# Expert outputs added to the tokens' rows in DRAM, unit by unit, in place of a gathered sum at the end

### Which function is being tuned?

```python
logits = einsum('nd,de->ne', t, router_w) + router_b
vals, idx = top_k(logits, 4)
wts = softmax(vals)
# rows sorted by expert; for every expert e and its rows:
hh = t[toks] @ w_up[e] + b_up[e]
glu = minimum(hh[:, :1024], 7); lin = clip(hh[:, 1024:], -7, 7)
y = (glu * sigmoid(1.702 * glu) * (lin + 1)) @ w_down[e] + b_down[e]
out = segment_sum(y * w[:, None], row_tok, num_segments=640)
x = layer_norm(ALPHA * x + gate2 * out, ln2_g, ln2_b)
```

### What was edited?

The buffer of all units' rows goes. In its place stands one buffer with the 640 tokens' rows and 32 spare rows, zeroed early on. ScalarE multiplies a unit's result by the rows' routing weights as it copies it out of PSUM, and GpSimd adds the 128 quarter rows to the tokens' rows in DRAM by one indirect DMA with an add. The weights of all units' rows are laid out in a table by small products at the start of the expert stage, which takes the place of two of five warm-up products; the loads of the first down-weights wait for it. Padding rows point to the spare rows, for reading and for adding. The combine stage loads the five tiles plainly, and TensorE adds each to the bias product by two products with the identity.

```diff
 (zero fill, in the attention stage)
-            sp.dma_start(v.d_y[MIN_UNITS * U:, :].rearrange("(p b) (q d) -> p (b q) d", p=P, q=4),
-                         yz.unsqueeze(1).to_broadcast([P, 4 * (MAX_UNITS - MIN_UNITS) * U // P, D // 4])
-                         ).then_inc(s["yz_out"], 16)
+            quarters = v.d_f.rearrange("t (c n) -> (t c) n", c=4)
+            sp.dma_start(quarters.rearrange("(p b) n -> p b n", p=P),
+                         yz.unsqueeze(1).to_broadcast([P, 4 * (TOK + U) // P, D // 4])).then_inc(s["yz_out"], 16)
+            sp.dma_start(v.d_u2[TOK:, :].rearrange("t (c n) -> (t c) n", c=4), yz).then_inc(s["yz_out"], 16)
...
 (router, GpSimd)
-            pool.tensor_tensor(hotm.rearrange("p t k u -> p t (k u)"), hotm.rearrange("p t k u -> p t (k u)"),
-                               v.const[:, C_TOK:C_TOK + NT].unsqueeze(2).to_broadcast([P, NT, TOPK * U]), ALU.mult
+            pool.tensor_tensor(hott, hotm, off_pad.unsqueeze(2).to_broadcast([P, NT, TOPK, U]), ALU.mult
+                               ).then_inc(s["rows_hot"], 1)
+            pool.tensor_tensor(v.hotw, hotm, v.wts.unsqueeze(3).to_broadcast([P, NT, TOPK, U]), ALU.mult
                                ).then_inc(s["rows_hot"], 1)
...
 (combine, SyncE)
+        sp.wait_ge(s["f_done"], 1)
+        for t in range(NT):
+            sp.dma_start(fs[:, t], v.d_f[t * P:(t + 1) * P, :]).then_inc(s["fs_in"][t], 16)
 (combine, GpSimd)
-        for t in range(NT):
-            if t >= BUF:
-                pool.wait_ge(s["yg_read"], t - BUF + 1)
-            for k in range(TOPK):
-                pool.indirect_dma_start(out=yg[:, (t % BUF) * TOPK + k], out_offset=None, in_=v.d_y,
-                                        in_offset=bass.IndirectOffsetOnAxis(ap=v.slot[:, t, k:k + 1], axis=0)
-                                        ).then_inc(s["yg_in"][t % BUF], 16)
 (combine, TensorE)
-            pe.wait_ge(s["dg_ready"], t + 1)
-            pe.wait_ge(s["yg_in"][t % BUF], 16 * TOPK * (t // BUF + 1))
-            for k in range(TOPK):
-                for c in range(2):
-                    ins = pe.matmul(S[2 * (t % 4) + c], dg[:, t, k, :],
-                                    yg[:, (t % BUF) * TOPK + k, c * 512:(c + 1) * 512],
-                                    start=False, stop=(k == TOPK - 1))
+            pe.wait_ge(s["fs_in"][t], FS_BASE[t] + 16)
+            for c in range(2):
+                ins = pe.matmul(S[2 * (t % 4) + c], v.ident, fs[:, t, c * 512:(c + 1) * 512], start=False, stop=True)
...
 (experts, SyncE, before the first down-weights)
+            sp.wait_ge(s["hot_acc"], 4)
 (experts, GpSimd)
+            def add_rows(b):
+                pool.tensor_copy(idx_y, v.table[:, bass.ds(b, 1)]).then_inc(s["idy_in"], 1)
+                pool.wait_ge(s["idy_in"], b + 1)
+                pool.sem_inc(s["idx_seen"], 1)
+                pool.indirect_dma_start(out=v.d_f.rearrange("t (c n) -> (t c) n", c=C4),
+                                        out_offset=bass.IndirectOffsetOnAxis(ap=idx_y, axis=0), in_=y, in_offset=None,
+                                        compute_op=ALU.add).then_inc(s["y_out"], 16)
+
             gather(0)
+            pool.wait_ge(s["xT_ready"], 1)
+            gather(1)
             total = cum(pool, 2 * NS, least=MIN_UNITS)
             with pool.Fori(0, total) as b:
-                pool.wait_ge(s["xT_ready"], b + 1)
-                gather(b + 1)
+                pool.wait_ge(s["xT_ready"], b + 2)
+                gather(b + 2)
+                pool.wait_ge(s["y_ready"], b + 2)
+                add_rows(b)
...
+            pool.wait_ge(s["y_out"], total * 16)
+            pool.sem_inc(s["f_done"], 1)
 (experts, ScalarE)
-                act.activation(y, Y[:, 0:256], ACT.Copy, scale=1.0 / SW_ALPHA).then_inc(s["y_ready"], 1)
-                act.wait_ge(s["y_ready"], b + 2)
-                for c in range(C4):
-                    act.dma_start(v.d_y[bass.ds(b * U, U), c * 256:(c + 1) * 256], y[c * U:(c + 1) * U, :]
-                                  ).then_inc(s["y_out"], 16)
+                act.activation(y, Y[:, 0:256], ACT.Copy, scale=wtab[:, b:b + 1] if isinstance(b, int)
+                               else wtab[:, bass.ds(b, 1)]).then_inc(s["y_ready"], 1)
+            gates(0)
+            rows_out(0)
+            with act.Fori(1, total) as b:
+                gates(b)
+                act.wait_ge(s["y_out"], b * 16)
+                rows_out(b)
 (experts, TensorE, ahead of the units)
-            for _ in range(5):
+            pe.wait_ge(s["rows_hot"], 2)
+            for t in range(NT):
+                for k in range(TOPK):
+                    ins = pe.matmul(S[5][k * U:(k + 1) * U, 0:HOT], v.hotw[:, t, k, :], v.hotd[:, t, k, :],
+                                    start=(t == 0), stop=(t == NT - 1))
+            ins.then_inc(s["hot_acc"], 1)
+            pe.wait_ge(s["wt_half"], 1)
+            pe.matmul(S[6][:, 0:HOT], v.rep, half_w, start=True, stop=True).then_inc(s["hot_acc"], 1)
+            for _ in range(3):
                 pe.matmul(S[7][:, :], v.ident, v.ident.unsqueeze(1).to_broadcast([P, 4, P]), start=True, stop=True)
```

More of the change, by code:

```diff
@@ L37 @@
 U = 32
+FS_BASE = [96, 96, 64, 256, 256]
 RUN_SIZES = ((4, 3), (2, 3), (1, 4))
@@ L62 @@
 C_PART = C_LEAST + NE
-NCONST = C_PART + (KMAX + 1) * NL
+C_PAD = C_PART + (KMAX + 1) * NL
+NCONST = C_PAD + 1
 assert NCONST <= BIAS_AT
@@ L97, in const_tables @@
     c[:, C_PART:C_PART + (KMAX + 1) * NL] = part.reshape(-1)
+    c[:, C_PAD] = 4 * (TOK + p % U) + p // U
     r = np.zeros((1 + DEC_B, NROWS), np.float32)
@@ L901, in _ @@
             sp.wait_ge(s["q_in"], 32)
-            sp.wait_ge(s["yz_out"], 16)
+            sp.wait_ge(s["yz_out"], 32)
             sp.wait_ge(s["C_out"], 16 * (1 + MH + 2))
@@ L1338, in stage_output_router @@
     dummy = v.cut(21580, 2, NE)
-    v.table = v.cut(2820, HOT + 1).bitcast(U32)
+    v.table = v.cut(2820, HOT + 2).bitcast(U32)
     v.order = v.cut(2960, NE).bitcast(I32)
@@ L1356, in stage_output_router @@
     rep1, rep, half = v.cut(small[17], NE), v.cut(small[18], P), v.cut(small[19], HOT)
-    quarter = v.cut(small[20], 2)
-    quarter_i, rk = v.cut(small[21], 1).bitcast(U32), v.cut(small[21] + 1, 1)
+    rk = v.cut(small[21] + 1, 1)
     need_sum, id_sum = v.cut(small[22], 1), v.cut(small[22] + 1, 1)
@@ L1364, in stage_output_router @@
     base = v.cut(11192, NT, TOPK, NE)
-    v.ohw = v.cut(2512, NT, NE)
+    v.ohw = v.cut(2432, NT, NE)
     topi = v.cut(21720, NT, 8).bitcast(U32)
-    v.slot = v.cut(2700, NT, TOPK).bitcast(U32)
+    slot = v.cut(22604, NT, TOPK).bitcast(U32)
     v.wts = v.cut(2720, NT, TOPK)
@@ L1372, in stage_output_router @@
     ohx = v.cut(11832, NT, TOPK, NE)
+    hott = v.cut(11192, NT, TOPK, U)
+    v.hotw, v.hotd, v.rep = v.cut(19384, NT, TOPK, U), hotd, rep
+    off_pad = v.cut(22440, NT, U)
     assert 21900 + (KMAX - 1) * NT * NE <= 22400
@@ L1477, in _ @@
                     pool.tensor_scalar(G[:, 2, 1], G[:, 2, 1], 1.0, None, ALU.add).then_inc(s["sc2_ready"], 1)
+            s["pool"](pool, pool.tensor_tensor(off_pad, v.const[:, C_TOK:C_TOK + NT].unsqueeze(2).to_broadcast([P, NT, U]),
+                                               iota[:, 0:U].unsqueeze(1).to_broadcast([P, NT, U]), ALU.subtract))
+            s["pool"](pool, pool.tensor_scalar(off_pad, off_pad, -float(TOK), None, ALU.add))
             pool.wait_ge(s["wts_ready"], NT)
@@ L1571, in _ @@
                 for k in range(TOPK):
-                    ins = pe.matmul(S[2][k * U:(k + 1) * U, 0:HOT], hotm[:, t, k, :], hotd[:, t, k, :],
+                    ins = pe.matmul(S[2][k * U:(k + 1) * U, 0:HOT], hott[:, t, k, :], hotd[:, t, k, :],
                                     start=(t == 0), stop=(t == NT - 1))
@@ L1650, in _ @@
             dve.memset(pack[:, :, :], 0.0)
[L1651 to L1654, removed]
+            link(dve.tensor_reduce(rep1, v.ident.rearrange("p (c r) -> p r c", c=4), AX.X, ALU.add))
             dve.tensor_copy(rep.rearrange("p (c r) -> p c r", c=4), rep1.unsqueeze(1).to_broadcast([P, 4, NE]))
@@ L1679, in _ @@
             off = v.const[:, C_PART:C_PART + KMAX * NL].rearrange("p (i g) -> p i g", i=KMAX)
-            mul = v.const[:, C_PART + KMAX * NL:NCONST].unsqueeze(1).to_broadcast([P, KMAX, NL])
+            mul = v.const[:, C_PART + KMAX * NL:C_PAD].unsqueeze(1).to_broadcast([P, KMAX, NL])
             link(dve.tensor_tensor(part_of, per[:, 0:NL].unsqueeze(1).to_broadcast([P, KMAX, NL]), mul, ALU.mult))
@@ L1722, in _ @@
             link(dve.tensor_reduce(slotf, base, AX.X, ALU.add))
-            link(dve.tensor_copy(v.slot, slotf))
-            dve.tensor_scalar(parts[:, 0], v.slot, U - 1, None, ALU.bitwise_and)
-            dve.tensor_scalar(parts[:, 1], v.slot, 5, None, ALU.logical_shift_right).then_inc(s["parts_ready"], 1)
+            link(dve.tensor_copy(slot, slotf))
+            dve.tensor_scalar(parts[:, 0], slot, U - 1, None, ALU.bitwise_and)
```

(64 more changed lines are left out.)

### What did one profiled run look like?

How to read it: one execution, slowest core, us unless ns; L and a number is a source line. 1 busy time by engine, 2 the same in 40 slices (tenths; PEclk the granted TensorE clock), 3 DMA queues, 4 the chain that set the end, 5 groups by cost and what they waited for, 6 DMA issues and landing times.

```text
span 1785.7 us, 52767 instructions
## 1 busy us (share of the span) xinstructions
PE 1648.2 (92%) x21069; PEld 975.6 (55%) x21070; DVE 715.3 (40%) x2226; ACT 342.1 (19%) x679; POOL 207.1 (12%) x276
## 2 busy tenths in 40 slices
PE   4999999799899967999899998998999999998997
PEld 1555447458676543555455554554555555554543
DVE  1441427527452674333233332332333333332327
ACT  0001212433011111222122221221222222221210
POOL 0000010110000311111111110110111111110126
PEclk9999999999898977999999998999999999999989
DMA  9625122750765269989988999899999989999995
GB/s 346 236 88 179 70 72 74 245 163 10 204 179 135 112 237 417 388 328 417 417 346 328 418 418 415 354 414 415 417 417 416 418 352 413 418 417 416 418 356 183
DMA packets 171070, 538.68 MB, mean 302 GB/s; under 512 B 25322, under 2 KB 75694, under 8 KB 138244
## 3 DMA queue, kind: packets, MB, share of 16 engines
q1 hardware_dynamic: 144592, 501.33, 72.5%
q0 software_dynamic: 7392, 22.81, 3.5%
q10 hardware_dynamic: 19028, 13.77, 2.5%
HBM read 502.56 MB, written 35.17 MB: 301 GB/s over the span
## 4 chain that ended last, share of the span: by engine, by line
PE 41%; DMA 15%; SPq 3%; DVE 1%; issue 0%; ACT 0%; ACTq 0%; POOLq 0%; POOL 0%; DVEq 0%
PE psum L1978 25%; DMA arena<-in_w_down 15%; PE psum L1986 13%; SPq L1886 2%; PE psum L1806 1%; SPq L1891 1%; PE psum L1790 1%; DMA arena<-d_u,arena 0%; PE psum L1797 0%; DVE arena L1843 0%; DVE arena L1835 0%; DVE arena L1837 0%; DVE arena L1832 0%; ACTq L1968 0%; DVE arena L1848 0%
## 5 line engine op out<-in xcount | busy, mean ns | idle before, releaser
L1978 PE MATMUL psum<-arena 128*32 128x320 f32 (+1 forms) x11904 | 670.4, 383 | 19.2 <-DMA arena<-in_w_up 17.6
L1978 PEld LDWEIGHTS psum<-arena 128*32 128x32 f32 x11904 | 391.9, 112 | 293.6 <-DMA arena<-in_w_up 21.2
L1986 PE MATMUL psum<-arena 128*32 128x256 f32 x5952 | 347.1, 384 | 15.0 <-DMA arena<-in_w_down 14.7
L2049 DVE STREAM_TRANSPOSE arena<-psum 128x320 f32<-128x320 f32 (+1 forms) x186 | 83.7, 450 | 574.0 <-PE psum L1978 574.0
L1986 PEld LDWEIGHTS psum<-arena 128*32 128x32 f32 x5952 | 185.3, 111 | 153.9 <-DVE arena L2059 22.1
L1961 ACT ACT_TABLE_LOAD x93 | 119.3, 1283 | 243.8 <-issue 224.8
L1961 ACT ACTIVATE arena<-arena 128x160 f32<-128x160 f32 (+1 forms) x186 | 57.8, 310 | 358.7 <-DVE arena L2053 358.7
L428 PE MATMUL psum<-arena 128*128 128x512 f32 (+1 forms) x320 | 115.1, 522 | 0.7 <-DMA arena<-in_w_in 0.7
L1937 POOL COPY arena<-arena 128x1 uint32 (+1 forms) x94 | 17.1, 182 | 843.5 <-DVE arena L2042 838.7
L1940 POOL DMA_INDIRECT arena<-d_u,arena x94 | 92.1, 980 | 74.0 <-POOL arena L1937 74.0
L428 PEld LDWEIGHTS psum<-arena 128*128 128x128 f32 x320 | 57.0, 191 | 58.8 <-issue 57.2
(11 more groups left out here) (390 smaller groups left out, 1392.5 us busy)
## 6 DMA issues: line engine op xcount, KB each, us to landing
arena<-in_w_up SPq DMA_DIRECT2D x96, 2048.0 KB, 21.7
arena<-in_w_down SPq DMA_DIRECT2D x64, 2048.0 KB, 30.3
arena<-in_w_up SPq DMA_DIRECT2D x64, 1024.0 KB
arena<-in_w_ada SPq DMA_DIRECT2D x10, 2048.0 KB, 17.8
d_y<-arena ACTq DMA_DIRECT2D x372, 32.0 KB, 5.5
arena<-in_w_in SPq DMA_DIRECT2D x5, 2048.0 KB, 10.0
d_y<-arena SPq DMA_DIRECT2D x1, 10240.0 KB, 34.4
arena<-in_cache_ckv SPq DMA_DIRECT2D x8, 1024.0 KB, 6.2
```

Source lines behind the costliest of these rows:

```text
L1978: ins = pe.matmul(S[h][c * U:(c + 1) * U, 0:2 * U * (b1 - b0)].rearrange("p (g b j) -> p g b j", g=2, j=U), xT[:, 2 * q + k, :], up[par][q ...
L1986: ins = pe.matmul(Y[c * U:(c + 1) * U, 0:256], hidT[:, n, :], down[par][n // 4][:, n % 4, c * 256:(c + 1) * 256], start=(n == 0), stop=(n ...
L2049: dve.transpose(wide, S[h][:, 0:2 * U * w]).then_inc(s["h_turned"], 1)
```

### How long did it take before?

| | before |
|---|---|
| median of 3 runs (lowest to highest) | 1790.87 us (1787.03 to 1791.19) |
| span of the profiled execution | 1785.7 us |
| TensorE busy | 1648.2 us, 92% |
| VectorE busy | 715.3 us, 40% |
| ScalarE busy | 342.1 us, 19% |
| GpSimd busy | 207.1 us, 12% |
| DMA, mean over the span | 302 GB/s, 538.68 MB |
| chain that ended last | TensorE 41%, DMA 15% |

### Did it help?

The edit cost 0.87% of the run time.

The changed kernel takes 1805.22 us (median of 4 runs, 1802.26 to 1810.69) beside 1789.51 us of the kernel before on the same chip (1787.03 to 1791.19): ratio 1.0087, 95% interval 1.0071 to 1.0102. It is slower by 0.9%, which is clear of the noise.

A forecast was written before the change was run, and what follows sets the result against it. Units held by TensorE and the weight stream at once; 1790.9 us, less 10 (tail), plus 6 (expert stage), plus 2 (ahead of it), less about 6 (zero fill, possible further tail gain): 1783 us, range 1772 to 1806.

The forecast's parts named there:

- What bounds the units: Expert units, 700 to 1700 us: held at once by TensorE (192.69 and 190.68 of 200 us) and the weight stream.
- The price of an add: Expert units: reading the destination costs half a store's time again, about 0.25 us a unit, 23 us of DMA time.
- How much of it comes through: Expert units: a quarter to a third of the adds' extra 23 us of DMA time lengthens the kernel, some 6 us.
- The landing of an add: Expert units: the next unit's rows are due after some 10 us, so a landing up to about 8 us hides.
- The combine stage: Tail after the units: VectorE's first tile 8 to 10 us earlier, then 7.4 us a tile; 10 us saved.
- The start of the units: Ahead of the expert units: extra table work costs about 2 us.
- The relief from the smaller zero fill: Zero fill shrinking from 10,240 KB: part of about 6 us saved, shared with a tail that may gain up to 15.
- The way to the other side: Expert units: adds cost twice a store, all comes through, only the tail's 10 us return; 1805 us; slower 0.30.

### Why was the prediction wrong?

**Main cause.** The add costs the DMA engines about two passes of a unit's 128 KB where the store cost one, in a stage in which those engines have no time left. The same scatter without its add took 1780.82 us in place of 1805.22, and the units' stage (first up-product to the end of the last down-product) 1027.2 us in place of 1049.0. Two plain scatters per unit, 256 KB without an add, took 1808.99 us and 1055.1 us. That the second pass is the read of the destination is inferred: the profile counts 405 GB/s with the adds, 416 with the two scatters and 417 before, and 12 GB/s of uncounted reads, an estimate from 11 adds of 128 KB in 120 us, close the gap. The Trainium skill, in "DMA: Bandwidth & Descriptors", section "Issuing engines are not separate DMA queues", says that transfers from the different engines all end on the same 16 DMA engines and interleave there; the trace agrees: weights came 2.8% slower (45.84 MB instead of 47.15 in the same 120 us) once the adds ran beside them in place of ScalarE's stores, although GpSimd issued the adds and SyncE the weights.

**What bounds the units: right.** The prediction had the stage held by TensorE and the weight stream at once, from a DMA share of 0.99 to 1.02. TensorE's waits for weights rose from 32.3 to 53.3 us, and those 21 us are most of the 26 by which the stage grew. With no rows sent out at all the stage took 1007.9 us and the waits 25.6 us, so DMA load taken off the stage shortens it.

**The price of an add: wrong, the step that failed.** It was put at half of a store's time more, 23 us of DMA time. Between 710 and 1700 us the adds took 7.1% of the engines' time, 70 us, and the stores before 3.7%, 37 us: nearly a whole store more, not half of one.

**How much of it comes through: wrong too.** A quarter to a third was let through, 6 us, beside a TensorE that was also nearly full; nothing in the trace was given for that fraction. Sending no rows at all in place of one plain scatter shortened the stage by 19.3 us (the kernel by 15.0), taking the add off the scatter shortened it by 21.8, and a second plain scatter lengthened it by 27.9: two thirds to nearly all of the 29 us that 12.2 MB take at 417 GB/s. The busy TensorE covered little: it waited 25 times for weights instead of 15, and loads of down-weights rose from 15% to 22% of the span in the chain that ended last. The two errors together turn +6 into +22.

**The landing of an add: the first took longer than allowed, and it was harmless.** Up to 8 us was called hidden. The first add was issued at 710.47 us and the next copy, which waits for it, began at 720.58, 10 us later. ScalarE's copies waited 74.9 us for adds in all (26 times), but no product of the units waited for a copy, so this is not where the time went:

```profile
ACT arena L1976 <- DMA d_f<-arena: 74.9, 26, 3.6
```

**The combine stage: right in size, in part by luck.** Ten microseconds were forecast and 11.6 came. VectorE's first tile came 7.1 us sooner, counted from the end of the units, a little less than the 8 to 10 forecast. Of these, 1.9 us are the earlier start of the bias work, as forecast (TensorE waited 0.93 us for ScalarE's copy instead of 2.87). The rest is the shorter product work, where a row was misread: two products a tile were put at 0.87 us, but the 64 matmuls in 27.73 us are four tiles of 16, two to a product, so two products are four matmuls; they took 1.78 us a tile (16 in 7.13). The last add was issued at 1745.98 and the loads behind it only at 1756.07, yet that was hidden behind the bias products, which ran until 1763.37. The other 4.5 us were not forecast: VectorE was to keep its 7.4 us a tile, but took 25.1 us from its first tile to its last in place of 29.6. It no longer waits for products before the second and third tile (1.23 and 1.30 us before); the remaining 2 us are not explained.

**The start of the units: nearly right, on the low side.** 2 us were put down. The first up-products began 2.6 us later, and then ScalarE loaded its table (1.28 us) inside the first unit instead of ahead of it, and the first products took 8.81 us instead of 7.11 at a lower granted clock (0.81 between 695.1 and 704.0 us, a mix of the two levels of 1.2 and 2.4 GHz; 1.00, the higher level, between 692.5 and 699.6 us before). TensorE had just stood idle for 3.41 us there instead of 1.40, but with the stores put back it had stood idle for 3.15 us and its first products took 7.11 us, so the idle time alone does not explain the clock. With the stores put back or the add left out the stage was still 1.3 to 4.3 us longer than before. Single profiles differ here by a few microseconds in when the stage begins, so these small terms are rough.

**The relief from the smaller zero fill: wrong.** Part of 6 us was allowed for it because it had taken 34.4 us to land. Between 330 and 400 us, where it ran, TensorE was busy 65 of 70 us before and after although the DMA share fell from 0.74 to 0.40, and the units began no sooner; no gain shows.

**The way to the other side** that the prediction named, an add at twice a store and all of it coming through, was priced at 1805 us, with 0.30 for a slower kernel. That is the time that came, and nearly the path. The rows already bore on it: a DMA share of 0.99 to 1.02 made it doubtful that two thirds of a new load would vanish, and reading 12 MB at 417 GB/s is 29 us, a number that could have been worked out beforehand. With the measured 22 in place of 6, and nothing for the zero fill, the same sum is 1790.9 - 10 + 22 + 2, about 1805 us.

### What carries over to other kernels?

Before an accumulating DMA to DRAM replaces a plain store in a stage where the DMA engines are full, price it as a read and a write, at twice the bytes, and take that from the stage's own rate; here two plain scatters were the right price within a few microseconds. Work moved from a short stage at the end into a long saturated one must be charged there at full price; here 11.6 us of a shorter end were bought with 22 us in the stage ahead of it. A TensorE busy 191 to 193 of 200 us beside a full weight stream was no cushion here.

### What did the runs show that was not expected?

The bytes that the profile counts seem to leave out what an add reads: 405 GB/s instead of 417 with the DMA engines full looked like a slower stream, and an estimated 12 GB/s of uncounted reads close the gap. GpSimd takes longer to issue an add than a plain scatter of the same rows, 1602 ns against 992 ns (medians); no product of the units waited for ScalarE's copies, which wait for the adds, so this was off the path here. And the plain scatter of 1 KB rows over DRAM took the engines no longer than the strided stores did, 3.0% against 3.7% of the same 990 us.
